# Convolution, SiLU, squares and row stores on pairs of 256-token blocks, with the middle tap on ScalarE, in a bidirectional gated-delta kernel on eight cores

## The chip, the cores and the metric

The kernel runs on the 8 cores of one Trainium2 chip. Every core does the same program on its own data, and no core waits for another. The time is the device time of the slowest core, in microseconds; less is better.

## What is computed

One layer of an encoder over 2048 tokens of width 1024. Of the reference this is what matters here:

```python
h = rmsnorm(x, norm_w[l])
proj = h @ w_in[l]                      # u_p | z_p | q | k | v | z_d | beta and decay logits
y_pool = pool_mixer(u_p, ...) * silu(z_p)          # centred windows of 2, 4, 8, 16 tokens
qkv = lax.conv_general_dilated(qkv, conv_w, ...)   # depthwise, 5 taps, 2 tokens to each side
qkv = jax.nn.silu(qkv)
q, k, v = jnp.split(qkv, 3, axis=-1)               # 8 heads of 128
o_f = gated_delta_chunked(q, k, v, g[:, :, 0], beta[:, :, 0])
o_b = fl(gated_delta_chunked(fl(q), fl(k), fl(v), fl(g[:, :, 1]), fl(beta[:, :, 1])))
o = rmsnorm(o_f + o_b, head_norm_w) * silu(z_d)
x = x + jnp.concatenate([y_pool, o], -1) @ w_out[l]
```

`gated_delta_chunked` normalises q and k (x / sqrt(sum of squares + eps)) and then carries a state of 128 x 128 per head from chunk to chunk; `fl` turns the order of the tokens round. At the end the rows are normalised once more.

## The kernel before, in words

**Who does what.** Core c puts out its own 256 tokens. It needs the state that the forward scan has at their start and the one that the backward scan has at their end, so it also runs the scans over the 7 other blocks of 256 tokens: c blocks forward, 7 - c backward (the "state" blocks 0 to 6). Block 7, `OWN_B`, is its own. `core_tokens` lays the tokens of the blocks out in the order in which they are scanned, and the taps of the convolution are stored once per block, reversed for a backward block.

**Units.** A unit is one head of q, k or v (128 channels) for one block: 24 matmuls of 128 x 128 by 260 tokens (256 and a halo of 2 on each side), since each float32 operand is split into a high and a low part and three of the four products are taken (`multiply_unit`). Own-block units take 272 columns, the halo of the pool windows. `plan` lists the units so that one weight tile serves two blocks (four for the first v units). A weight tile is loaded by SP, split by ScalarE (`w_hi`, L219) and GpSimd (`w_lo`, L225).

**What happens to a unit.** ScalarE copies the product from its PSUM bank to a row (L438 in the first stage, L1538 in the second); VectorE makes the five taps on it, one multiplication (L263) and four multiply-adds (L261), each waiting for the one before; ScalarE takes SiLU in place (L442, L1544), and for k and q also squares into another tile (L447, L1552), whose sums TensorE takes against a column of ones (L556, L1613); a DMA stores the rows to `kvq_rows`. The own block is stored a second time with its tokens turned (L1557).

**The stages.** `stage_first` goes in rounds. Round r normalises block r (ScalarE squares L411 and root L420, VectorE reductions L621, reciprocal L630 and 8 scalings L633, ScalarE and GpSimd the two parts `x_hi` L432 and `x_lo` L507) and works through the units that `rounds` gives it, six a round from round 2 to 7, and 27 in the last, where the gate tables are also made. Each engine's program is written out in this order, and each engine takes its instructions strictly in order; semaphores (`unit_ps`, `evacuated`, `tap`, `silu_done`, `sq_done`, `sums_done`, `stored`) connect them. There are 3 rows, 4 accumulators, 2 square tiles and 4 PSUM banks. `stage_beside` runs 13 steps of the scan of the state blocks and multiplies 72 more units beside them: `spread` divides their matmuls over 13 positions a step, and `calm_places` puts convolution, SiLU and store of a unit at the next of the positions `CALM`, one after another. Here there are 3 rows, 5 accumulators and 2 banks. `stage_own` runs the last 6 steps with the pool and gate units, and `stage_output` the output projection.

**State.** During the scan over the 14 chunks of state blocks `scan_state` adds the state, times 1 or 0 (`save`), to a second one after every block (L1257), so that each core keeps the one at its turn.

## Time and profile before

| what | value |
|---|---|
| time, median of 3 runs (range) | 1153.81 us (1148.51 to 1160.99) |
| the profiled execution | 1162.57 us |
| its span on the slowest core, core 7 | 1160.8 us |
| spans of the eight cores | 1132.1 to 1160.8 us |
| PE busy, share of the span | 86% |
| DVE (VectorE) busy | 71% |
| ACT (ScalarE) busy | 49% |
| POOL (GpSimd) busy | 44% |

The profile is of one execution, 8.8 us above the median of the runs. PE is TensorE's matmuls, whose busy time is modelled, so that a share near 100% isn't TensorE at its peak. The first stage ends at about 340 us, the second at 849 us, the own stage at 1085 us of core 7. "PEclk" is the share of the full TensorE clock that was granted.

### The profile page before, as it was taken

How to read it: one execution, taken by the hardware profiler on the slowest of the kernel's cores; microseconds unless marked ns; L12 is line 12 of the kernel's file. 1: busy time of each engine (PE TensorE's matmuls, PEld its weight loads, DVE VectorE, ACT ScalarE, POOL GpSimd, SP SyncE). 2: the span in 40 equal slices, each digit the busy share in tenths (PEclk: the TensorE clock that was granted, in tenths of full speed). 3: DMA queues.
4: the chain of work that ended last, by engine and by line, in shares of the span. 5: the costliest groups of instructions: out<-in, count | busy, mean ns of one | idle time of the engine just before them, and what ended most of it. 6: DMA issues, size and time to landing. Idle time of an engine off the chain costs nothing. (4 is left out here: it accounts for less than half of the span.)

```text
span 1160.8 us, 22030 instructions; the slowest of 8 cores (1132.1 to 1160.8 us)
## 1 busy us (share of the span) xinstructions
PE 994.1 (86%) x8110; PEld 925.9 (80%) x8110; DVE 821.8 (71%) x1631; ACT 573.7 (49%) x1285; POOL 506.3 (44%) x713
## 2 busy tenths in 40 slices
PE   0698888897958699988999998999778997999897
PEld 0497777787958699988899887988767897999775
DVE  3899999978955587778777886587855552443583
ACT  2344554443334375546665666466434543533652
...
GB/s 236 110 109 88 99 118 82 65 74 59 88 123 104 183 141 112 137 172 164 122 115 158 178 160 146 162 185 134 120 202 140 125 167 155 161 65 63 215 201 56
DMA packets 175994, 153.66 MB, mean 132 GB/s; under 512 B 56064, under 2 KB 143504, under 8 KB 174736
## 3 DMA queue, kind: packets, MB, share of 16 engines
...
q14 instruction: 41, 0.34, 0.1%
...
## 5 line engine op out<-in xcount | busy, mean ns | idle before, releaser
L225 POOL TENSOR_TENSOR w_lo<-w_raw,w_hi 128x1024 fp32r<-128x1024 f32 x88 | 213.0, 2423 | 349.7 <-ACT w_hi L219 348.0
L261 DVE SCALAR_TENSOR_TENSOR be_acc<-own_raw,vecs_sb,be_acc 128x256 f32<-128x256 f32 x288 | 195.2, 678 | 10.3
L261 DVE SCALAR_TENSOR_TENSOR fi_acc<-fi_row,vecs_sb,fi_acc 128x256 f32<-128x256 f32 x256 | 164.7, 643 | 9.1
L246 PE MATMUL bank<-fi_x_hi,w_hi 128*128 128x260 f32 x512 | 155.0, 303 | 5.1 <-POOL fi_x_lo L507 5.1
L246 PE MATMUL bank<-fi_x_lo,w_hi 128*128 128x260 f32 x512 | 150.5, 294 | 0.0
L246 PE MATMUL bank<-fi_x_hi,w_lo 128*128 128x260 f32 x512 | 150.5, 294 | 0.0
L246 PE MATMUL bank<-x_late_hi,w_hi 128*128 128x260 f32 x384 | 115.6, 301 | 21.6 <-PEq L347 11.1
L246 PE MATMUL bank<-x_own_hi,w_hi 128*128 128x272 f32 (+1 forms) x384 | 117.4, 306 | 7.0 <-POOL w_lo L225 7.0
L246 PE MATMUL bank<-x_own_lo,w_hi 128*128 128x272 f32 (+1 forms) x384 | 117.2, 305 | 0.0
L219 ACT ACTIVATE w_hi<-w_raw 128x1024 fp32r<-128x1024 f32 x88 | 93.0, 1057 | 48.7 <-DMA w_raw<-in_w_tiles 48.6
L246 PE MATMUL bank<-x_own_hi,w_lo 128*128 128x272 f32 (+1 forms) x384 | 116.6, 304 | 0.0
L246 PE MATMUL bank<-x_late_lo,w_hi 128*128 128x260 f32 x384 | 114.3, 298 | 0.0
L246 PE MATMUL bank<-x_late_hi,w_lo 128*128 128x260 f32 x384 | 114.0, 297 | 0.0
L246 PEld LDWEIGHTS bank<-fi_x_hi,w_hi 128*128 128x128 f32 x512 | 103.1, 201 | 6.6 <-issue 5.9
L246 PEld LDWEIGHTS bank<-fi_x_lo,w_hi 128*128 128x128 f32 x512 | 103.1, 201 | 0.2
L246 PEld LDWEIGHTS bank<-fi_x_hi,w_lo 128*128 128x128 f32 x512 | 102.7, 201 | 0.0
L246 PEld LDWEIGHTS bank<-x_late_hi,w_hi 128*128 128x128 f32 x384 | 75.6, 197 | 23.5 <-issue 11.3
L1379 POOL TENSOR_TENSOR sc_t_blocks<-sc_t_blocks,sc_product 64x14 f32<-64x14 f32 (+6 forms) x252 | 81.0, 322 | 19.7
L442 ACT ACTIVATE fi_acc<-fi_acc 128x256 f32<-128x256 f32 x64 | 26.7, 417 | 127.2 <-DVE fi_acc L261 127.1
L1377 POOL TENSOR_TENSOR sc_product<-sc_l_blocks,sc_t_blocks 64x14 f32<-64x14 f32 (+6 forms) x252 | 75.5, 300 | 18.7
L246 PEld LDWEIGHTS bank<-x_own_hi,w_hi 128*128 128x128 f32 x384 | 75.9, 198 | 9.4 <-POOL w_lo L225 8.1
L1369 POOL TENSOR_SCALAR sc_t_blocks<-sc_l_blocks 64x256 f32<-64x256 f32 x18 | 20.5, 1137 | 144.2 <-DMA sc_l_blocks<-l_rows 144.2
...
## 6 DMA issues: line engine op xcount, KB each, us to landing
...
kvq_rows<-be_acc ACTq DMA_DIRECT2D x69, 128.0 KB, 3.3
kvq_rows<-fi_acc SPq DMA_DIRECT2D x64, 128.0 KB, 2.0
```

The lines of the kernel that those rows point to most:

```text
L219: act.activation(sh.w_hi[weight_slot(t)][:, :, :], sh.w_raw[raw_slot(t)][:, :, :], ACT.Copy).then_inc(sh.w_hi_done, 1)
L225: pool.tensor_tensor(sh.w_lo[weight_slot(t)][:, :, :], sh.w_raw[raw_slot(t)][:, :, :], sh.w_hi[weight_slot(t)][:, :, :].bitcast(F32), ALU. ...
L246: last = pe.matmul(bank[:, 0:width], w[:, k, :], v[:, k, part], start=(m == 0), stop=(m == 3 * KT - 1))
L261: dve.scalar_tensor_tensor(acc, src, w, acc, ALU.mult, ALU.add).then_inc(sh.tap, 1)
L442: act.activation(acc[u % NACC][:, :], acc[u % NACC][:, :], ACT.Silu).then_inc(silu_done, 1)
L1369: chained(pool.tensor_scalar(t[:, :, :], l_turned[:, :, :].rearrange("q s c -> q c s"), -1.0, None, ALU.mult))
L1377: chained(pool.tensor_tensor(product, l_turned[:, s, s + 1:SUB].unsqueeze(2).broadcast_to(shape), t[:, s, 0:s].unsqueeze(1).broadcast_to(s ...
L1379: chained(pool.tensor_tensor(t[:, s + 1:SUB, 0:s], t[:, s + 1:SUB, 0:s], product, ALU.subtract))
```

## The change

The blocks are ordered so that two neighbours, 0 and 1, 2 and 3, 4 and 5, 6 and the own one, are scanned in one direction: `passes` starts with the direction whose number of blocks is even, and the own block continues the second. The taps are thus stored once per pair, and one instruction can do both blocks of a pair. For half of the cores the whole order of the own block is turned (`own_token`), and the output rows are put back in place by the caller.

- `GROUPS`: units of one head in the two blocks of a pair form a group; the 8 q units are groups of one. 64 units of the first stage are 32 groups, 72 of the second are 40.
- The copy to the row is followed by `centre_tap` on ScalarE: it multiplies the product in PSUM by the middle tap and writes the accumulator. VectorE makes the other four taps, each over both blocks (128 x 512).
- SiLU, squares and the store are one instruction for a group (the turned store of the own block stays by itself). Rows are now 2 of double width, accumulators 3 of double width, squares 1 in the first stage.
- The waits for a free accumulator (its store landed, its squares taken) move from VectorE's first tap to ScalarE's middle tap.
- Own q, k and v units take 260 columns instead of 272. The state is saved after 3 blocks instead of 7, and the pool windows take one more multiply-add for each of 8 units.

```diff
+GROUPS = []
+for u, x in enumerate(UNITS[:N_BESIDE]):
+    if x.kind != "q" and x.block % 2:
+        GROUPS[-1] += (u,)
+    else:
+        GROUPS.append((u,))
...
+def centre_tap(act, sh, u, bank, acc):
+
+    x = UNITS[u]
+    act.activation(acc, bank[:, HALO:HALO + OWN], ACT.Copy, scale=sh.conv(x.block, HALO, CONV_TILE[x.kind] + x.h)
+                   ).then_inc(sh.evacuated, 1)
...
+def convolve(dve, sh, g, row, acc):
+
+    units = GROUPS[g]
+    x, n_units = UNITS[units[0]], len(units)
+    dve.wait_ge(sh.evacuated, units[-1] + 1)
+    for n, tap in enumerate(OTHER_TAPS):
         if n:
-            dve.wait_ge(sh.tap, u * CONV_K + n)
-            dve.scalar_tensor_tensor(acc, src, w, acc, ALU.mult, ALU.add).then_inc(sh.tap, 1)
-        else:
-            dve.tensor_scalar(acc, src, w, None, ALU.mult).then_inc(sh.tap, 1)
+            dve.wait_ge(sh.tap, g * N_TAPS + n)
+        dve.scalar_tensor_tensor(acc[:, 0:n_units, :], row[:, 0:n_units, tap:tap + OWN],
+                                 sh.conv(x.block, tap, CONV_TILE[x.kind] + x.h), acc[:, 0:n_units, :],
+                                 ALU.mult, ALU.add).then_inc(sh.tap, 1)
...
-        NROW, NACC = 3, 4
+        NROW, NACC = 2, 3
...
                 def evacuate(u):
+                    g = GROUP_OF[u]
+                    half = GROUPS[g].index(u)
                     act.wait_ge(sh.unit_ps, u + 1)
-                    if u >= NROW:
-                        act.wait_ge(sh.tap, (u - NROW + 1) * CONV_K)
-                    act.activation(row[u % NROW][:, :], sh.ps[u % NPROJ][:, 0:BW], ACT.Copy).then_inc(sh.evacuated, 1)
...
+                    if g >= NROW and half == 0:
+                        act.wait_ge(sh.tap, (g - NROW + 1) * N_TAPS)
+                    act.activation(row[g % NROW][:, half, :], sh.ps[u % NPROJ][:, 0:BW], ACT.Copy)
+                    if g >= NACC and half == 0:
+                        act.wait_ge(stored[g % NACC], g // NACC * 16)
+                        if g - NACC in key_of:
+                            act.wait_ge(sq_done, key_of[g - NACC] + 1)
+                    centre_tap(act, sh, u, sh.ps[u % NPROJ], acc[g % NACC][:, half, :])
...
-                        if u:
-                            silu(u - 1)
+                        if u == GROUPS[GROUP_OF[u]][0] and GROUP_OF[u]:
+                            silu(GROUP_OF[u] - 1)
...
     first_unit, n_units, n_steps = N_FIRST, N_BESIDE - N_FIRST, len(STEPS_FIRST)
     reached, ends = spread(n_units, [FIRST_SHARE] + [10] * (n_steps - 1))
-    NROW, NACC, NTURN = 3, 5, 4
+    NROW, NACC, NTURN = 2, 3, 4
```

Names in the rows below begin with fi_ for tiles of the first stage, be_ for those of the second and sc_ for the scan's; the semaphores that a row waits for stand in brackets.

**The order on ScalarE, first stage, in a round of six units.** Before, the copy of a unit (L438) is followed by SiLU and squares of the unit before it; this is the round from its first unit's copy on.

```order
L438 ACTIVATE fi_row<-bank 128x260 [waits tap,unit_ps]
L219 ACTIVATE w_hi<-w_raw 128x1024 [waits unit_ps,w_in0]
L442 ACT_TABLE_LOAD
L442 ACTIVATE fi_acc<-fi_acc 128x256 [waits tap]
L447 ACTIVATE fi_sq<-fi_acc 128x256 [waits fi_sums_done,fi_silu_done]
L438 ACTIVATE fi_row<-bank 128x260 [waits tap,unit_ps]
L442 ACTIVATE fi_acc<-fi_acc 128x256 [waits tap]
L447 ACTIVATE fi_sq<-fi_acc 128x256 [waits fi_sums_done,fi_silu_done]
L438 ACTIVATE fi_row<-bank 128x260 [waits tap,unit_ps]
L219 ACTIVATE w_hi<-w_raw 128x1024 [waits unit_ps,w_in0]
```

After the change, in the same round from its third unit's copy on (L494 is the copy, L290 the middle tap, L247 the high part of a weight, L503 SiLU, L508 squares, L486 the high part of a block):

```order
L494 ACTIVATE fi_row<-bank 128x260 [waits unit_ps]
L290 ACTIVATE fi_acc<-bank,vecs_sb 128x256
L247 ACTIVATE w_hi<-w_raw 128x1024 [waits unit_ps,w_in0]
L494 ACTIVATE fi_row<-bank 128x260 [waits tap,unit_ps]
L290 ACTIVATE fi_acc<-bank,vecs_sb 128x256 [waits fi_sq_done,fi_stored2]
L503 ACTIVATE fi_acc<-fi_acc 128x512 [waits tap]
L508 ACTIVATE fi_sq<-fi_acc 128x512 [waits fi_sums_done,fi_silu_done]
L494 ACTIVATE fi_row<-bank 128x260 [waits unit_ps]
L290 ACTIVATE fi_acc<-bank,vecs_sb 128x256
L247 ACTIVATE w_hi<-w_raw 128x1024 [waits unit_ps,w_in0]
L486 ACTIVATE x_late_hi<-fi_x_raw 128x8x260 [waits fi_x_ht]
```

SiLU and squares of a pair now stand between the first and the second half of the next pair, so the second half, for which that pair's taps on VectorE wait, is copied only when the pair before it has been convolved.

**The order on VectorE in such a round.** Before (L630 reciprocal, L633 scalings, L621 reductions):

```order
L630 RECIPROCAL fi_rstd<-fi_root 128x260 [waits fi_x_ht,fi_x_root]
L633 SCALAR_TENSOR_TENSOR fi_x_raw<-fi_x_raw,vecs_sb,fi_rstd 128x260 [waits fi_x_rstd]
L633 SCALAR_TENSOR_TENSOR fi_x_raw<-fi_x_raw,vecs_sb,fi_rstd 128x260 x7
L263 TENSOR_SCALAR fi_acc<-fi_row,vecs_sb 128x256 [waits evacuated,fi_sq_done,fi_stored3]
L261 SCALAR_TENSOR_TENSOR fi_acc<-fi_row,vecs_sb,fi_acc 128x256 [waits tap] x4
L263 TENSOR_SCALAR fi_acc<-fi_row,vecs_sb 128x256 [waits evacuated,fi_sq_done,fi_stored0]
L261 SCALAR_TENSOR_TENSOR fi_acc<-fi_row,vecs_sb,fi_acc 128x256 [waits tap] x4
L621 TENSOR_REDUCE fi_ss<-fi_squares 128x260 [waits fi_x_ps,fi_x_sq] x2
L263 TENSOR_SCALAR fi_acc<-fi_row,vecs_sb 128x256 [waits evacuated,fi_sq_done,fi_stored1]
L261 SCALAR_TENSOR_TENSOR fi_acc<-fi_row,vecs_sb,fi_acc 128x256 [waits tap] x4
```

After (L692, L695 and L683 are the same three, L302 the taps of a pair):

```order
L692 RECIPROCAL fi_root<-fi_root 128x260 [waits fi_x_ht,fi_x_root]
L695 SCALAR_TENSOR_TENSOR fi_x_raw<-fi_x_raw,vecs_sb,fi_root 128x260 [waits fi_x_rstd]
L695 SCALAR_TENSOR_TENSOR fi_x_raw<-fi_x_raw,vecs_sb,fi_root 128x260 x7
L302 SCALAR_TENSOR_TENSOR fi_acc<-fi_row,vecs_sb,fi_acc 128x512 [waits evacuated]
L302 SCALAR_TENSOR_TENSOR fi_acc<-fi_row,vecs_sb,fi_acc 128x512 [waits tap] x3
L683 TENSOR_REDUCE fi_ss<-fi_squares 128x260 [waits fi_x_ps,fi_x_sq] x2
L302 SCALAR_TENSOR_TENSOR fi_acc<-fi_row,vecs_sb,fi_acc 128x512 [waits evacuated]
L302 SCALAR_TENSOR_TENSOR fi_acc<-fi_row,vecs_sb,fi_acc 128x512 [waits tap] x3
L302 SCALAR_TENSOR_TENSOR fi_acc<-fi_row,vecs_sb,fi_acc 128x512 [waits evacuated]
```

Six units of one and four instructions have become three pairs of four, and the reductions stand between the first and the second pair.

**The order on ScalarE in the second stage, about position 11 of step 0.** Before (L1544 SiLU, L1552 squares, L1496 the store, L1538 a unit's copy):

```order
L1552 ACTIVATE be_sq<-be_acc 128x256 [waits be_silu_done]
L1496 DMA kvq_rows<-be_acc 128x2x128 [waits be_silu_done]
L1538 ACTIVATE own_raw<-bank 128x260 [waits tap,unit_ps]
L1544 ACTIVATE be_acc<-be_acc 128x256 [waits tap]
L1552 ACTIVATE be_sq<-be_acc 128x256 [waits be_silu_done]
L1544 ACTIVATE be_acc<-be_acc 128x256 [waits tap]
```

After (L1627, L1635, L1571 and L1613 are the same four, L290 the middle tap):

```order
L1627 ACTIVATE be_acc<-be_acc 128x512 [waits tap]
L1635 ACTIVATE be_sq<-be_acc 128x512 [waits be_silu_done]
L1571 DMA kvq_rows<-be_acc 128x4x128 [waits be_silu_done]
L1613 ACTIVATE own_raw<-bank 128x260 [waits tap,unit_ps]
L290 ACTIVATE be_acc<-bank,vecs_sb 128x256 [waits be_sq_done,be_stored0]
L1627 ACTIVATE be_acc<-be_acc 128x512 [waits tap]
```

The copy of a pair's first half is followed by a middle tap that waits for the store of the pair three before it (`be_stored0`), which stands one row ahead of the copy here.

## Rows read from the trace of the kernel before

**Rows 1.** Spans and granted clocks of two cores, one on each die.

```profile
core 0: 1143.3 us, clock 0.938
...
core 7: 1160.8 us, clock 0.910
```

**Rows 2.** Windows of core 7: length, busy us (instructions) by engine, PEclk, DMA share, GB/s.

```profile
60.00:239.00 179.00, 156.72 (x1085) 140.65 (x1084) 169.23 (x232) 87.47 (x151) 65.23 (x22) 0.91 0.31 94
...
402.00:835.00 433.00, 403.86 (x3804) 385.40 (x3800) 336.41 (x767) 261.44 (x669) 242.41 (x425) 0.98 0.52 147
849.00:1085.00 236.00, 214.98 (x1879) 205.22 (x1878) 104.21 (x280) 99.27 (x262) 118.70 (x193) 0.87 0.44 128
119.30:151.30 32.00, 26.92 (x193) 24.15 (x192) 30.70 (x42) 16.59 (x30) 12.17 (x4) 0.95 0.37 118
```

**Rows 3.** Timeline of VectorE: start, length, instruction (idle before it).

```profile
49.32 6.24 DVE L261 SCALAR_TENSOR_TENSOR fi_acc<-fi_row,vecs_sb,fi_acc 128x256 f32<-128x256 f32 x4
...
121.15 5.38 DVE L633 SCALAR_TENSOR_TENSOR fi_x_raw<-fi_x_raw,vecs_sb,fi_rstd 128x260 f32<-128x260 f32 x8
...
126.83 2.05 DVE L261 SCALAR_TENSOR_TENSOR fi_acc<-fi_row,vecs_sb,fi_acc 128x256 f32<-128x256 f32 x4
...
131.15 3.86 DVE L621 TENSOR_REDUCE fi_ss<-fi_squares 128x260 f32<-128x1040 f32 x2
...
142.13 6.44 DVE L261 SCALAR_TENSOR_TENSOR fi_acc<-fi_row,vecs_sb,fi_acc 128x256 f32<-128x256 f32 x4
...
151.30 1.78 DVE L630 RECIPROCAL fi_rstd<-fi_root 128x260 f32<-128x260 f32 x1 [0.37 <-ACT fi_root L420]
```

**Rows 4.** Timeline of ScalarE in the same round.

```profile
129.69 0.37 ACT L438 ACTIVATE fi_row<-bank 128x260 f32<-128x260 f32 x1
129.95 1.05 ACT L219 ACTIVATE w_hi<-w_raw 128x1024 fp32r<-128x1024 f32 x1
...
140.50 1.93 ACT L432 ACTIVATE x_late_hi<-fi_x_raw 128x2080 fp32r<-128x2080 f32 x1
...
148.61 0.42 ACT L442 ACTIVATE fi_acc<-fi_acc 128x256 f32<-128x256 f32 x1 [5.92 <-DVE fi_acc L261]
...
149.49 1.28 ACT L420 ACT_TABLE_LOAD   x1
150.79 0.48 ACT L420 ACTIVATE fi_root<-bank,fi_eps 128x260 f32<-128x260 f32 x1
```

**Rows 5.** Timeline of GpSimd in the same round.

```profile
131.08 2.42 POOL L225 TENSOR_TENSOR w_lo<-w_raw,w_hi 128x1024 fp32r<-128x1024 f32 x1 [5.63 <-ACT w_hi L219]
139.54 2.40 POOL L225 TENSOR_TENSOR w_lo<-w_raw,w_hi 128x1024 fp32r<-128x1024 f32 x1 [6.04 <-ACT w_hi L219]
142.58 4.67 POOL L507 TENSOR_TENSOR x_late_lo<-fi_x_raw,x_late_hi 128x2080 fp32r<-128x2080 f32 x1 [0.63 <-ACT x_late_hi L432]
```

**Rows 6.** Durations of two lines of VectorE, ns min/median/max.

```profile
L261 DVE SCALAR_TENSOR_TENSOR fi_acc<-fi_row,vecs_sb,fi_acc x256: 483/485/4882, 49.3 to 336.8; 128x256 f32<-128x256 f32 x128
...
L1257 DVE SCALAR_TENSOR_TENSOR sc_state<-sc_state,cores_sb x14: 740/744/1109, 474.8 to 943.0; 128x512 f32<-128x512 f32 x14
```

**Rows 7.** Waits of TensorE from 402 to 835 us: total, times, longest.

```profile
PE bank L948 <- DVE sc_r L1238: 10.2, 7, 1.9
...
PE bank L1000 <- DVE sc_lt_pack L1271: 4.0, 5, 0.9
PE bank L1045 <- DVE sc_m_both L1288: 3.6, 5, 1.1
PE bank L1000 <- DMA sc_x_odd<-x_rows: 2.5, 3, 1.1
```

**Rows 8.** Groups by form: busy, mean ns, idle before.

```profile
L246 PE MATMUL bank<-x_late_lo,w_hi 128*128 128x260 f32 x384 | 114.3, 298 | 0.0
...
L246 PE MATMUL bank<-x_own_lo,w_hi 128*128 128x272 f32 x256 | 78.1, 305 | 0.0
```

**Rows 9.** The page on DMA issues: KB each, median us to landing.

```profile
kvq_rows<-be_acc ACTq DMA_DIRECT2D x69, 128.0 KB, 3.3
```

316 lines of the change are left out of this document (173 added, 143 removed).

## The prediction

> **What bounds the kernel now.** I read the spans and clocks, then the windows by stage, then for each stage what its busiest engine does in one period, and last who waits. The profiled execution took 1162.57 us, 1.8 more than the span of core 7 [rows 1]. The sum is made against it; the median of the runs, 1153.81, lies 8.76 lower, and the same change is put on it. Core 7 had a granted clock of 0.87 from 849 to 1085 us [rows 2], and 0.910 over the span where core 0 had 0.938 [rows 1]: part of the distance between the dies is clock, and the change doesn't touch it.
>
> First stage, 60 to 239 us: VectorE is busy 169.2 of 179 us, TensorE 156.7 [rows 2]. One round of six units, from 119.3 to 151.3 us, is the period: VectorE 30.7 of 32.0 us, TensorE 26.9, ScalarE 16.6 [rows 2]. VectorE sets it, and the reader should see of what the 32.0 us are made [rows 3]: reciprocal 1.8, scalings 5.4, reductions 3.9, six convolutions. An undisturbed convolution is the row of four multiply-adds, 2.05, plus its first tap, together one per 2.35 (four such rows stand 2.35 apart in the round). 6 x 2.35 is 14.1. The remaining 7 or so are single instructions that wait for GpSimd: the row at 142.13 has the same four multiply-adds in 6.44 us, 4.4 more, and beside it GpSimd makes a part of a block in 4.67 [rows 5]. A multiply-add on two SBUF tiles that comes while a large GpSimd instruction runs ends only behind it; the longest took 4882 ns where the median is 485 [rows 6].
>
> Second stage, 402 to 835 us: TensorE is busy 403.9 of 433, VectorE 336.4 [rows 2]. TensorE sets it, and what it waits for is mostly VectorE: 10.2 + 4.0 + 3.6 = 17.8 us in 17 waits, against 2.5 for the DMA of the inverted blocks [rows 7]. The own stage is TensorE's too: 215.0 of 236, VectorE 104.2 [rows 2].
>
> **The change in the first stage.** On VectorE a tap on a pair is 128 x 512. Its nearest row is L1257, the same operation on 128 x 512 in 744 ns [rows 6]; four of them with 0.04 between are 3.1 us for two units, where 4.7 went before. So 3 x (4.7 - 3.1) = 4.8 us of work leave a round. Does the period get shorter by this? Here the order decides. ScalarE's second copy of a pair comes behind SiLU and squares of the pair before, and these wait for that pair's taps. VectorE thus can't work ahead: taps of B, then SiLU and squares of B on ScalarE, then copy and middle tap, and only then taps of C. I follow the chain from the reciprocal on, times in us, with SiLU and squares on 512 elements at 0.63 + 0.03 each (between 0.42 for 256 and 1.05 for 1024, [rows 4]), copy and middle tap at 0.27 apart (L438 to L219, [rows 4]) and 0.1 to signal:
> - Reciprocal and scalings with their wait for GpSimd end at 7.1, as before (119.34 to 126.45). Taps of A: 10.2. Reductions: 14.1 [rows 3].
> - Meanwhile ScalarE does SiLU and squares of A (to 11.6), copy and middle tap (12.2), the high part of a weight, 1.05 (13.2). GpSimd's low part, 2.40 [rows 5], runs to 15.7. Before, this one lay beside the reductions, which don't wait for GpSimd; now B's first tap does, to 16.2. Taps of B end at 18.6.
> - SiLU and squares of B 19.9, copy, middle tap and signal 20.6. C's first two taps end at 22.1. High part of a weight to 21.6, high part of the block, 1.93 [rows 4], to 23.6; low parts on GpSimd 21.7 to 24.1 and to 28.8. C's third tap waits for the one (24.6), its fourth for the other (29.4).
> - Nothing is left for VectorE: SiLU and squares 30.7, table load 1.28 and root 0.48 [rows 4]: the next reciprocal is at 32.5. Before, the sixth convolution lay beside these.
>
> So a round takes 32.5 instead of 32.0. The 4.8 us are given back: 7.1 behind GpSimd in the taps of B and C where 6.5 stood before, 2.0 ahead of C, and 3.1 at the end where VectorE was idle for 0.4. TensorE, 26.9, fits. For four rounds that is +2. The round before them gains: unit 0's taps, 6.24 us at 49.32 with GpSimd beside them [rows 3], now come with unit 1's, behind the next scalings; by the same chain the reciprocal at 87.4 comes 2.5 earlier. The last round, where five convolutions ahead of the gate chain become three pairs (11.8 to 9.3 us), -1.5. Together **-2.0**. The bounds: with every tap clear of GpSimd (7.1 less) a round is bounded by TensorE's 26.9, 5 less each; with a weight that lands late on top (it is needed 0.7 us after it is due) up to 1.5 more each. I take the chain, since each of its links is a row.
>
> ScalarE pays 64 middle taps in this stage, some 0.27 each, and saves on the pairs; it has 15.4 us of a round free. The middle tap's price has no row of its own: L438, 0.37 [rows 4], is the same form without a scale, and even at 0.37 the chain grows by 0.1 a copy. The waits for store and squares of the pair three before are met by a whole round.
>
> By the Trainium skill ("VectorE: DVE Perf Modes", the section on the TRN2 errata) a float32 operation on two tensors takes (N + 151) / 0.96 ns, 691 at 512, where the row has 744; by the Trainium skill's figure a round would be 0.6 us shorter, an estimate, and the row is what I used.
>
> **The change in the second stage.** TensorE: 24 own units x 24 matmuls take 260 instead of 272 columns. The rows differ by 305 - 298 = 7 ns, the other two operands' by about 5, so 576 x 6 ns = **-3.5** [rows 8]. VectorE: the convolutions fall from 72 x (0.35 + 4 x 0.485) = 165 us undisturbed to 32 x 4 x 0.744 + 8 x 4 x 0.485 = 111, and eight savings of the state at 0.74 go. About half of TensorE's 17.8 us for VectorE should go with a third of its load: **-9** (bounds 0 and -18). ScalarE: 72 middle taps at 0.27 are +19 us, pairs give back 7 + 3, and 32 fewer store issues do the rest; but the first middle tap of a pair now waits for the store of the pair three before, 3.3 us after its issue [rows 9], twice that if a pair's 256 KB take double. At four places store and copy stand next to each other (steps 0, 8, 9, 10), with matmuls of 2 to 4 us between. Behind it on ScalarE wait the weight's high part and the scan's exponentials, and TensorE behind those: **+2.5** (0 to 13). TensorE's waits for squares, and the two ends of stages, stay.
>
> **Own stage and output.** Eight more multiply-adds of 0.485 where VectorE is half idle [rows 2]: **+0.5** at most. Six of the 14 state savings, and the one at the turn to the own block, were not waited for. The output stage reads its squares from another tile: nothing.
>
> Sum: -2.0 - 3.5 - 9 + 2.5 + 0.5 = -11.5, so 1151.1 for such an execution and **1142** against the median.
>
> **Rival: the work saved on VectorE reaches the span.** VectorE is the busiest engine of the first stage, and it loses 4.8 us a round; if ScalarE's order doesn't hold it back, five rounds give 24 and the last round some 5, and in the second stage up to 18 instead of 9, with 3.5: -47 or so, 1108. For it speaks the window [rows 2]; against it the chain above, in which VectorE idles 5 us a round. The same section of the Trainium skill has the rule that would lead here: part of an instruction's cost is fixed, so fewer and longer ones are faster. The trace agrees on the price of one (485 for 256, 744 for 512), which isn't the span.
>
> **Rival between:** the same with GpSimd's instructions missing about half of the taps: 2.5 a round, -13 more than the forecast, 1128.
>
> **Rival: slower, by GpSimd's inversion.** The small blocks are inverted in 28 short instructions a step on GpSimd, which take turns with VectorE's taps. A tap now holds for 744 instead of 485 ns. If eight taps of a step lie beside the inversion, it ends 8 x 0.26 = 2.1 us later, over 12 steps 25. It decides when the DMA of the inverted blocks is what TensorE waits for last; three waits of 2.5 us in 433 say that three steps have no slack there [rows 7]. With the gain of 9 lost as well, 1142 + 25 + 9 less what slack covers, some 1170. Against: there are fewer taps, 4 for what were 10 instructions.
>
> **Chances.** A measurement of this kernel tells about 1% from no change. Forecast (1133 to 1152) 0.55, between 0.17, the full gain 0.13, slower 0.15. That the change doesn't do what it says I leave out, as the order shows it. The forecast lies on the border of 1% (1142.3), half of it beyond: faster 0.27 + 0.17 + 0.13 = 0.57, less some for a median that moves by 0.5% of itself: 0.52; slower by over 1% 0.14; the same 0.34. The range takes in the full gain's near side and the slower case's: 1112 to 1164; the forecast's own is 1133 to 1152.
>
> **What would show it.** In the profile after: reciprocals 32 to 33 us apart in the first stage with VectorE idle about 5 us of each, waiting for ScalarE's middle tap and root; 512-wide taps of 744 ns, and some of 2.5 and 4.9 us; the first stage ending at 336 to 340 us; TensorE's waits for VectorE from 402 to 835 near 9 us, and no long wait of ScalarE at a middle tap for a store. The prediction is wrong if the reciprocals come 27 us apart (then GpSimd or ScalarE don't do what the chain says), if L1000's counterpart waits for the inverted blocks in most steps, or if another die is granted less clock, as from 849 us here.

## The result and the profile after

The changed kernel takes 1165.13 us (median of 20 runs, 1159.66 to 1208.71), the kernel before beside it on the same chips 1156.86 (20 runs). The ratio of their runs is 1.0068, 95% interval 1.0046 to 1.0090: slower by 0.7%, some 8 us, where 11.5 less were forecast. In some executions one die is granted visibly less clock than the other (0.79 in the one of 1208.71 us): the ratios leave these out, and stages are compared by the mean over the eight cores, or where that hides something by cores with the same clock.

The cores after, as in [rows 1]:

```profile
core 0: 1170.7 us, clock 0.910
...
core 7: 1148.4 us, clock 0.931
```

Windows of core 7 after, as in [rows 2]; the last one is a round from reciprocal to reciprocal:

```profile
60.00:239.00 179.00, 152.86 (x1045) 136.62 (x1044) 146.04 (x124) 93.22 (x151) 65.88 (x22) 0.90 0.28 91
402.00:835.00 433.00, 404.43 (x3766) 387.36 (x3765) 254.42 (x585) 276.18 (x685) 246.69 (x423) 0.96 0.53 149
849.00:1085.00 236.00, 208.26 (x1908) 198.65 (x1909) 109.27 (x292) 109.81 (x281) 117.94 (x193) 0.93 0.47 141
...
119.20:152.30 33.10, 28.67 (x193) 25.62 (x193) 27.61 (x23) 17.59 (x29) 12.62 (x4) 0.90 0.36 120
```

VectorE did lose the work: 336 to 254 us in the second stage, 169 to 146 in the first, 30.7 to 27.6 in a round. But the round is 33.1 us long, not 32.0, and in 433 us of the second stage TensorE is as busy as before. The profiled execution took 1172.46 us, 7.3 above the median, as the one before was 5.7 above its own. To see where the time went I cut each core's trace into stages, at VectorE's reciprocals (one per round) and at ScalarE's first and last copy of a product in each stage. Means of the eight cores, us:

| stage | before | after | difference | forecast |
|---|---|---|---|---|
| start to the fourth reciprocal | 86.2 | 85.8 | -0.4 | -2.5 |
| the four full rounds | 127.8 | 132.4 | +4.6 | +2 |
| the last round, gate tables | 116.6 | 118.6 | +2.0 | -1.5 |
| turn to the second stage | 20.3 | 20.5 | +0.2 | 0 |
| second stage | 480.6 | 485.3 | +4.7 | -10 |
| own stage | 243.2 | 244.5 | +1.3 | +0.5 |
| output | 70.5 | 68.9 | -1.6 | 0 |

In the last round before, cores 4 and 5 were granted a clock of 0.77, the other six 0.92 to 0.94. These six took 114.4 us for it and the same six after, at 0.91, 118.6, so that the change there is nearer to +4.2.

**A round after.** VectorE in the round of [rows 3], core 7:

```profile
119.21 1.78 DVE L692 RECIPROCAL fi_root<-fi_root 128x260 f32<-128x260 f32 x1 [3.15 <-ACT fi_root L474]
121.02 5.41 DVE L695 SCALAR_TENSOR_TENSOR fi_x_raw<-fi_x_raw,vecs_sb,fi_root 128x260 f32<-128x260 f32 x8
126.35 3.10 DVE L302 SCALAR_TENSOR_TENSOR fi_acc<-fi_row,vecs_sb,fi_acc 128x512 f32<-128x512 f32 x4
129.37 3.84 DVE L683 TENSOR_REDUCE fi_ss<-fi_squares 128x260 f32<-128x1040 f32 x2
133.13 4.62 DVE L302 SCALAR_TENSOR_TENSOR fi_acc<-fi_row,vecs_sb,fi_acc 128x512 f32<-128x512 f32 x4
139.75 9.43 DVE L302 SCALAR_TENSOR_TENSOR fi_acc<-fi_row,vecs_sb,fi_acc 128x512 f32<-128x512 f32 x4 [2.00 <-ACT fi_acc L290]
152.32 1.78 DVE L692 RECIPROCAL fi_root<-fi_root 128x260 f32<-128x260 f32 x1 [3.15 <-ACT fi_root L474]
```

ScalarE and GpSimd around the third pair, as in [rows 4, 5]:

```profile
137.78 0.63 ACT L503 ACTIVATE fi_acc<-fi_acc 128x512 f32<-128x512 f32 x1 [4.77 <-DVE fi_acc L302]
138.45 0.63 ACT L508 ACTIVATE fi_sq<-fi_acc 128x512 f32<-128x512 f32 x1
138.98 0.37 ACT L494 ACTIVATE fi_row<-bank 128x260 f32<-128x260 f32 x1
139.25 0.47 ACT L290 ACTIVATE fi_acc<-bank,vecs_sb 128x256 f32<-128x256 f32 x1
139.61 1.06 ACT L247 ACTIVATE w_hi<-w_raw 128x1024 fp32r<-128x1024 f32 x1
140.56 1.94 ACT L486 ACTIVATE x_late_hi<-fi_x_raw 128x2080 fp32r<-128x2080 f32 x1
```

```profile
140.74 2.78 POOL L253 TENSOR_TENSOR w_lo<-w_raw,w_hi 128x1024 fp32r<-128x1024 f32 x1 [5.90 <-ACT w_hi L247]
143.49 5.14 POOL L568 TENSOR_TENSOR x_late_lo<-fi_x_raw,x_late_hi 128x2080 fp32r<-128x2080 f32 x1
```

The reader should see three things. The first pair's four taps, clear of GpSimd, take 3.10 us. The third pair's take 9.43: they start 2.00 us late, since ScalarE does SiLU and squares of the pair before between the two copies of this one, and then run into GpSimd's two instructions, which start at that moment because the copy, `w_hi` and `x_late_hi` stand in one row on ScalarE. And nothing is left for VectorE behind them: 3.15 us idle until the root. Over the first stage the taps after, as in [rows 6], have a median near the 744 ns of L1257 and a longest of 5 us, behind the low part of a block:

```profile
L302 DVE SCALAR_TENSOR_TENSOR fi_acc<-fi_row,vecs_sb,fi_acc x128: 733/752/5065, 57.9 to 340.9; 128x512 f32<-128x512 f32 x128
```

**The second stage after.** TensorE's waits, core 7, as in [rows 7] (total, times, longest):

```profile
PE bank L1063 <- DMA sc_x_odd<-x_rows: 8.1, 4, 2.3
PE bank L282 <- POOL w_lo L253: 5.8, 2, 5.1
PE bank L1108 <- DVE sc_m_both L1346: 4.0, 3, 2.0
PE bank L1011 <- DVE sc_r L1301: 3.1, 3, 1.8
PE bank L1063 <- DVE sc_lt_pack L1329: 2.7, 3, 1.1
PE bank L1001 <- ACT sc_vp L1281: 2.4, 3, 1.2
PE bank L1108 <- ACT sc_x_turned L1220: 2.3, 2, 1.6
```

The waits for VectorE fell from 17.8 to 9.8 us, about as forecast; the one for the DMA of the inverted blocks rose from 2.5 to 8.1 and one for the turned blocks came. Over the whole stage and eight cores (means): VectorE 16.2 to 9.9, inverted blocks 10.6 to 17.2, ScalarE 3.4 to 6.6, `w_lo` 9.0 to 9.7; in sum 39.2 to 43.4, so that these waits make 4.2 of the stage's 4.7 us. Of the 10.6 most is one wait of each core at the stage's beginning. Between 402 and 835 us a core has none to three such waits before and four to eight after.

I followed the inverted blocks back, step by step (means of steps 3 to 13 and eight cores, us). In each step SyncE stores the scaled blocks (`l_rows`) and loads them back, GpSimd inverts them, and SyncE stores the inverted ones and loads them for TensorE (`x_odd`). "Way" is from VectorE's last scaled block (`sc_lt`) to the issue of `x_odd`:

| kernel | `l_rows` issued | until landed | to the inversion | inversion | to `x_odd` | way | TensorE's wait for `x_odd` | stage |
|---|---|---|---|---|---|---|---|---|
| before | 0.28 | 4.63 | 4.05 | 14.90 | 5.43 | 29.3 | 10.6 | 480.6 |
| after | 0.80 | 5.67 | 3.83 | 15.46 | 5.72 | 31.5 | 17.2 | 485.3 |
| e5, single units | 0.35 | 5.50 | 3.91 | 14.72 | 5.64 | 30.1 | 8.8 | 475.4 |
| e6, taps halved | 0.36 | 3.94 | 3.96 | 14.31 | 5.40 | 28.0 | 7.3 | 492.8 |
| e7, `l_rows` first | 0.47 | 4.68 | 4.31 | 15.48 | 5.62 | 30.6 | 15.4 | 482.9 |
| e13, taps by unit | 0.30 | 5.01 | 3.94 | 14.80 | 5.58 | 29.6 | 11.7 | 480.8 |

The way is 2.2 us longer in the mean of these steps (from 0.2 shorter to 4.6 longer by step), and the waits at its end grew by 6.7 us in the whole stage: most steps had slack for most of it. The 2.2 are 1.6 in the store (0.5 until it is issued, 1.0 until it has landed), 0.6 in the inversion and 0.3 behind it, less 0.2 in the load.

### The profile page after: what moved, and what is told of

It reads as the page before. It is cut to its first block and busy times, and to the rows that moved or that the text cites. A ratio compares the mean times of both kernels' runs of the same rounds, so it can differ in the third digit from the quotient of the medians.

```text
span 1170.7 us, 21422 instructions; the slowest of 8 cores (1143.9 to 1170.7 us)
## 1 busy us (share of the span) xinstructions
PE 991.4 (85%) x8110; PEld 923.5 (79%) x8110; DVE 699.2 (60%) x1235; ACT 606.4 (52%) x1325; POOL 518.1 (44%) x713
## 5 line engine op out<-in xcount | busy, mean ns | idle before, releaser
L253 POOL TENSOR_TENSOR w_lo<-w_raw,w_hi 128x1024 fp32r<-128x1024 f32 x88 | 219.2, 2494 | 364.0 <-ACT w_hi L247 362.5
L302 DVE SCALAR_TENSOR_TENSOR fi_acc<-fi_row,vecs_sb,fi_acc 128x512 f32<-128x512 f32 x128 | 151.7, 1185 | 49.1 <-ACT fi_acc L290 45.6
L302 DVE SCALAR_TENSOR_TENSOR be_acc<-own_raw,vecs_sb,be_acc 128x512 f32<-128x512 f32 (+1 forms) x160 | 149.4, 934 | 35.3 <-ACT be_acc L290 31.0
L282 PE MATMUL bank<-x_late_hi,w_hi 128*128 128x260 f32 x384 | 116.6, 304 | 22.5 <-POOL w_lo L253 12.2
L282 PE MATMUL bank<-x_own_lo,w_hi 128*128 128x260 f32 (+2 forms) x384 | 117.8, 307 | 0.0
L282 PE MATMUL bank<-x_own_hi,w_hi 128*128 128x260 f32 (+2 forms) x384 | 117.2, 305 | 0.5 <-POOL w_lo L253 0.5
L282 PE MATMUL bank<-x_own_hi,w_lo 128*128 128x260 f32 (+2 forms) x384 | 117.1, 305 | 0.0
L247 ACT ACTIVATE w_hi<-w_raw 128x1024 fp32r<-128x1024 f32 x88 | 93.4, 1061 | 32.7 <-DMA w_raw<-in_w_tiles 32.6
L1435 POOL TENSOR_TENSOR sc_product<-sc_l_blocks,sc_t_blocks 64x14 f32<-64x14 f32 (+6 forms) x252 | 78.5, 312 | 18.7
L282 PEld LDWEIGHTS bank<-x_own_lo,w_hi 128*128 128x128 f32 x384 | 77.7, 202 | 1.6
```

What stands on the lines that cost most here:

```text
L247: act.activation(sh.w_hi[weight_slot(t)][:, :, :], sh.w_raw[raw_slot(t)][:, :, :], ACT.Copy).then_inc(sh.w_hi_done, 1)
L253: pool.tensor_tensor(sh.w_lo[weight_slot(t)][:, :, :], sh.w_raw[raw_slot(t)][:, :, :], sh.w_hi[weight_slot(t)][:, :, :].bitcast(F32), ALU. ...
L282: last = pe.matmul(bank[:, 0:width], w[:, k, :], v[:, k, part], start=(m == 0), stop=(m == 3 * KT - 1))
L302: dve.scalar_tensor_tensor(acc[:, 0:n_units, :], row[:, 0:n_units, tap:tap + OWN], sh.conv(x.block, tap, CONV_TILE[x.kind] + x.h), acc[:, ...
L1435: chained(pool.tensor_tensor(product, l_turned[:, s, s + 1:SUB].unsqueeze(2).broadcast_to(shape), t[:, s, 0:s].unsqueeze(1).broadcast_to(s ...
```

## The experiments

All ran five rounds beside the kernel before; "rounds" are the four full rounds of the first stage, "second" the second stage, both means of eight cores of the profiled run. Ratios are to the kernel before, with 95% intervals.

| run | what differs from the changed kernel | median us | ratio | rounds | second |
|---|---|---|---|---|---|
| (after) | | 1165.13 | 1.0068 (1.0046 to 1.0090) | 132.4 | 485.3 |
| e1 | SiLU behind the second copy, first stage | 1153.03 | 0.9953 (0.9919 to 0.9986) | 121.1 | 486.5 |
| e2 | low part of a block in 8 pieces | 1147.59 | 0.9921 (0.9896 to 0.9947) | 118.5 | 484.5 |
| e3 | single units in the first stage | 1148.48 | 0.9922 (0.9888 to 0.9955) | 119.1 | 486.5 |
| e4 | single units in the second stage | 1155.99 | 1.0000 (0.9968 to 1.0031) | 132.4 | 475.9 |
| e5 | single units in both | 1142.78 | 0.9826 (0.9779 to 0.9874) | 119.7 | 475.4 |
| e6 | taps of the second stage in halves | 1174.72 | 1.0121 (1.0090 to 1.0152) | 132.4 | 492.8 |
| e7 | `l_rows` ahead of v | 1158.89 | 0.9998 (0.9968 to 1.0027) | 132.3 | 482.9 |
| e8 | 272 columns | 1164.77 | 1.0013 (0.9980 to 1.0046) | 132.4 | 483.1 |
| e9 | e1 + e2 + e4 | 1149.91 | 0.9926 (0.9883 to 0.9969) | 121.2 | 478.3 |
| e10 | e5 + e2 | 1126.50 | 0.9714 (0.9680 to 0.9748) | 107.5 | 477.2 |
| e11 | e10 + weights' low parts in 4 pieces | 1142.80 | 0.9852 (0.9809 to 0.9895) | 107.0 | 490.8 |
| e12 | the kernel before + e2 | 1147.31 | 0.9926 (0.9873 to 0.9979) | 121.1 | 482.4 |
| e13 | taps by unit, second stage | 1156.62 | 0.9972 (0.9949 to 0.9995) | 132.4 | 480.8 |
| e14 | middle tap on VectorE, second stage | 1165.78 | 1.0064 (1.0038 to 1.0089) | 132.4 | 485.1 |

How large a difference has to be can be read from kernels whose second stage is the same: 480.6 and 482.4 us (before, e12), 484.5 to 486.5 (after, e1, e2, e3), 475.4 to 478.3 (e4, e5, e9, e10). Less than 3 us says nothing, and the three groups stand apart. Half a point between two ratios says nothing either: e8 adds work to the changed kernel and came out at 1.0013.

The eight executions of e5 go from 1129 to 1153 us, and the profiled one is the shortest of them. Its full rounds and its second stage agree with those of e3 and e4, so they are used below.

### The first stage: ScalarE's order, GpSimd's length, or the pair

**e1.** ScalarE's order alone.

```diff
-                        if u == GROUPS[GROUP_OF[u]][0] and GROUP_OF[u]:
+                        if u == GROUPS[GROUP_OF[u]][-1] and GROUP_OF[u]:
                             silu(GROUP_OF[u] - 1)
```

> One line of the changed kernel: in the first stage ScalarE does SiLU and squares of the pair before behind the second copy of a pair, not between its two copies. Theory of ScalarE's order: in the changed kernel a round takes 33.1 us, with 2.0 in which VectorE waits for a middle tap and 3.2 in which it waits for the root; in this order VectorE has the third pair's rows early, does its taps before GpSimd's low part of the block runs, and a round falls to what TensorE and ScalarE allow, 27 to 29 us: 4 to 6 us in each of four rounds and some in the rounds beside them, 20 to 28 us in all, 1137 to 1145. Rival, GpSimd alone: the taps wait for the low parts wherever they stand, the round stays at 32 to 33 us and the time within 4 us of the changed kernel's 1165.

Measured: a round 30.3 us instead of 33.1, and 1.1 points of the ratio (hundredths of the time before), 13 us. The order is a cause, but half of what was expected of it came. The third pair on core 1, and the four rounds of cores 1 and 7:

```profile
132.70 9.39 DVE L302 SCALAR_TENSOR_TENSOR fi_acc<-fi_row,vecs_sb,fi_acc 128x512 f32<-128x512 f32 x4 [0.72 <-ACT fi_acc L290]
142.29 1.78 DVE L692 RECIPROCAL fi_root<-fi_root 128x260 f32<-128x260 f32 x1 [0.20 <-ACT fi_root L474]
```

```profile
85.50:201.10 115.60, 105.76 (x762) 94.56 (x761) 106.21 (x92) 71.05 (x113) 50.42 (x16) 0.96 0.35 111
82.90:210.40 127.50, 121.30 (x765) 108.52 (x764) 112.40 (x92) 71.08 (x113) 51.50 (x16) 0.78 0.30 99
```

The waits ahead of the taps and of the root fell from 2.00 and 3.15 us to 0.72 and 0.20. The taps still take 9.39 us behind GpSimd, which the expectation had taken for avoided. And a round now depends on TensorE's clock: 28.9 us on the cores with 0.96, 30.8 with 0.89, 31.9 with 0.78. In the changed kernel's order it doesn't: in e8 cores 4 and 5 had 0.81 in these rounds and took 33.1 us like the others.

**e2.** GpSimd's long instruction alone.

```diff
-                    pool.tensor_tensor(lo, raw(b)[:, :, :], hi.bitcast(F32), ALU.subtract).then_inc(x_ready, 1)
+                    for k in range(KT):
+                        last = pool.tensor_tensor(lo[:, k, :], raw(b)[:, k, :], hi.bitcast(F32)[:, k, :], ALU.subtract)
+                    last.then_inc(x_ready, 1)
```

> The changed kernel with GpSimd's low part of a block in the first stage made in 8 instructions of one eighth instead of one of 4.7 to 5.2 us; ScalarE's order as in the changed kernel. Theory of GpSimd's long instruction: the last tap of the third pair waits for an eighth and not for the whole, ends at about 25 instead of 30.0 us after the reciprocal, and a round takes 28 to 29 us instead of 33.1: some 16 to 20 us less in all, 1145 to 1149. Rival: the part of the block is what the next units need, and in pieces it ends later (each piece with its own start and turns with the taps), so a round falls by less than 2 us and TensorE waits for the low part.

Measured: 29.6 us a round, a little over the 28 to 29 expected, and 1.5 points, 17 us, the theory's size. VectorE's third pair and GpSimd beside it, core 7:

```profile
136.60 5.49 DVE L302 SCALAR_TENSOR_TENSOR fi_acc<-fi_row,vecs_sb,fi_acc 128x512 f32<-128x512 f32 x4 [2.00 <-ACT fi_acc L290]
145.25 1.78 DVE L694 RECIPROCAL fi_root<-fi_root 128x260 f32<-128x260 f32 x1 [3.16 <-ACT fi_root L474]
```

```profile
137.59 2.81 POOL L253 TENSOR_TENSOR w_lo<-w_raw,w_hi 128x1024 fp32r<-128x1024 f32 x1 [5.90 <-ACT w_hi L247]
140.36 6.59 POOL L569 TENSOR_TENSOR x_late_lo<-fi_x_raw,x_late_hi 128x260 fp32r<-128x260 f32 x8
```

The taps take 5.49 us, not 9.43; the waits ahead of them and behind them stand as they were. The pieces together take 6.59 us, more than the 5.14 of the whole, and nobody waits for that. The Trainium skill ("SBUF — State Buffer", the section on who interferes with whom) says that a VectorE instruction with two inputs in SBUF and a GpSimd instruction that reads SBUF exclude each other for the whole instruction. By that rule the trace agrees: the wait went with the length of GpSimd's instruction, and the reductions, with one input, took 3.86 us at 131.15 before, beside `w_lo` from 131.08 on [rows 3, 5], and 3.84 in the changed kernel, where `w_lo` overlaps them by 0.8 us only.

**e3.** In the first stage each unit has its own taps, SiLU, squares and store (three rows, four accumulators, as before), the middle tap stays on ScalarE.

```diff
-    if x.kind != "q" and x.block % 2:
+    if x.kind != "q" and x.block % 2 and u >= N_FIRST:
         GROUPS[-1] += (u,)
```

> Only the second stage keeps pairs: in the first stage the four taps, SiLU, squares and the store are of one unit each, in the order of the kernel before, with the middle tap on ScalarE. If the pairs are what costs the first stage 33.1 us a round and 2.9 more at the squares of the last round, a round takes at most 32 us (before: 31.95) and the time is 5 to 9 us under the changed kernel's. If the middle tap on ScalarE costs it, a round stays at 33.

Measured: 29.8 us a round, 17 us in all where 5 to 9 were expected. Not only is the pairs' loss gone, the round is 2.2 us under that of the kernel before. So of the change's two parts in this stage the middle tap on ScalarE gains 8.7 us in four rounds, and the pairs, with all that changes with them (rows, accumulators, the order on ScalarE), cost 13.3.

**e9.** Pairs with both cures, and single units in the second stage (the diffs of e1, e2 and, below, e4).

> Pairs in the first stage with both cures (SiLU and squares behind the second copy, GpSimd's low part of a block in 8 pieces), single units in the second. If the pair itself is good for the first stage once nothing holds it back, a round takes what TensorE needs, 27 to 28 us (with single units 29.8), and the time is 10 us under that of single units everywhere: some 1132. Rival: what bounds a round is then ScalarE's chain of root, squares of a block, and copies, or TensorE, and a round stays at 28.5 to 29.5; the time is within 4 us of 1143.

Measured: 30.3 us a round and 1149.91 us. Both lie beyond even the rival's 28.5 to 29.5 and 1139 to 1147, but its mechanism is there: VectorE no longer sets the round. The two cures don't add. In a round of 30.8 us on core 3 there is a ring. TensorE waits 2.4 us for the squares of the last pair that was convolved. From then on it is busy without a break, 22 us, until the product after whose copy ScalarE loads its table and takes the root; copy, table, root and what ScalarE does from there to the pair's squares are the other 8.8. This round on core 3:

```profile
119.90:150.70 30.80, 28.30 (x192) 25.46 (x192) 23.83 (x23) 17.88 (x30) 13.71 (x12) 0.89 0.43 135
```

Behind each of the four waits of 2.4 us the granted clock was 0.50 for 6.8 us.

**e5.** No pairs at all: e3 and e4 together.

```diff
-    if x.kind != "q" and x.block % 2:
-        GROUPS[-1] += (u,)
-    else:
-        GROUPS.append((u,))
+    GROUPS.append((u,))
```

> No pairs at all: what is left of the change is the middle tap on ScalarE, the 260 columns of the own units and the blocks' new order. If the costs of the pairs in the two stages are apart from each other, the stages take what they took alone: 119 us for four rounds (before 127.8, changed 132.4) and 476 for the second stage (before 480.6, changed 485.3), so some 9 + 5 + 2 = 16 us under the kernel before and 24 to 27 under the changed one, 1138 to 1142. If the gain of the one is given back in the other, 1148 or more.

Measured: 1142.78, just above the range, ratio 0.9826, 2.4 points under the changed kernel, and the stages as each had alone (119.7 and 475.4). The last round fell too, 118.6 to 114.0. This is the change's middle tap and columns without its pairs: 1.7% faster than before (1.3 to 2.2).

**e10.** e5 and the pieces of e2 (both diffs above).

> Single units in both stages, middle tap on ScalarE, GpSimd's low part of a block in 8 pieces. Taps of 485 ns wait for GpSimd as those of 744 do: where the third pair lost 5 us to the long instruction, a unit's row of taps loses up to 4.4; a round should fall from 29.8 to 27.5 to 28.5 us, 6 to 9 us in all, some 1135. Rival: with single units the round of 29.8 us is bounded by something else than that wait, and stays within 0.5 us.

Measured: 1126.50, ratio 0.9714, the fastest of all: 2.9% under the kernel before. It is more than was expected, 26.9 us a round for 27.5 to 28.5. A round of core 7:

```profile
113.00:139.80 26.80, 25.28 (x192) 22.56 (x192) 26.12 (x37) 18.56 (x35) 14.05 (x12) 1.00 0.39 108
```

VectorE is busy 26.1 of 26.8 us, TensorE 25.3; in the round of [rows 2] VectorE had 30.7 of 32.0. There is little left for either to wait for. Part of the gain over e9 and e5 is clock: in these rounds five cores were granted 1.00 and the others 0.97 to 0.98, where e5 had 0.91 to 0.94 and e9 0.89 to 0.93. TensorE is busy 25.6 us of a round in the mean, where it was 27.9 in e9. On core 7 it waits 0.8 to 1.4 us a round for squares, and behind one of these four waits the clock was 0.50, for 3.4 us. How much of the 3.4 us a round between e9 and e10 comes by the clock was not taken apart.

**e12.** The pieces in the kernel before (the diff of e2).

> The kernel before, with GpSimd's low part of a block in 8 pieces and nothing else. VectorE is busy 30.7 of 32.0 us of a round there, some 7 of them waits for GpSimd inside its instructions. If the long instruction's share of these (4.4) is given back, a round falls from 31.95 to some 28 to 29, 12 to 16 us in all, 1145. Rival: VectorE's shorter instructions take turns with GpSimd's pieces and wait as long in sum; a round falls by less than 1 us.

Measured: 30.3 instead of 31.95 us a round where 28 to 29 were expected, 6.7 in the four, and 0.7% in all, some 9 us of the expected 12 to 16. The pieces aren't free: 839 and 888 ns in the mean, where an eighth of 4.67 us [rows 5] is 584:

```profile
L508 POOL TENSOR_TENSOR fi_x_lo<-fi_x_raw,fi_x_hi 128x260 fp32r<-128x260 f32 x32 | 25.7, 839 | 4.6 <-ACT fi_x_hi L432 4.5
L508 POOL TENSOR_TENSOR x_late_lo<-fi_x_raw,x_late_hi 128x260 fp32r<-128x260 f32 x24 | 20.5, 888 | 1.8 <-ACT x_late_hi L432 1.8
```

**e11.** The weights' low parts in pieces as well, in all stages.

```diff
+    for k in range(0, KT, 2):
+        last = pool.tensor_tensor(sh.w_lo[weight_slot(t)][:, k:k + 2, :], sh.w_raw[raw_slot(t)][:, k:k + 2, :],
+                                  sh.w_hi[weight_slot(t)][:, k:k + 2, :].bitcast(F32), ALU.subtract)
```

> The same with the low parts of the weights in four pieces of a quarter (2.4 us as one), in all stages. If VectorE's waits behind these cost anything, a round falls further, by up to 2 us, and the second stage by 2 to 4 us. Rival: a weight's low part is then later, as VectorE's taps come between its pieces, and TensorE waits for it: the second stage is 2 to 6 us longer.

Measured: the rival's direction, at more than twice its size. Rounds hardly change (107.0 against 107.5), the second stage is 13.6 us longer than in e10, with 22.5 us of waits for the inverted blocks (10.9 in e10) and 14.0 for `w_lo` (10.9). In pieces the weights' low parts hold GpSimd for 127 us of the stage instead of 94. The way to the inverted blocks is 32.5 us instead of 30.3, of which the inversion itself has only 0.3 (15.0 for 14.7); most of the rest lies in the store of the scaled blocks, issued later and landing later. Why that is so was not tested.

### The second stage: which part of the pair costs it

**e4.** Single units in the second stage (three rows, five accumulators).

```diff
-    if x.kind != "q" and x.block % 2:
+    if x.kind != "q" and x.block % 2 and u < N_FIRST:
         GROUPS[-1] += (u,)
...
-    NROW, NACC, NTURN = 2, 3, 4
+    NROW, NACC, NTURN = 3, 5, 4
```

> Only the first stage keeps pairs: in the second stage the four taps, SiLU, squares and stores are of one unit each, with the middle tap on ScalarE and 260 columns. Theory of the inversion and its DMAs (taps of 744 ns and stores of 256 KB make the way from the scaled blocks to the inverted ones 35.2 us instead of 33.3 a step): the way falls back to about 33.5, TensorE's waits for the inverted blocks from 17 to 10 us, and the second stage from 485 to 476 to 480 us. Rival, the middle tap on ScalarE is what delays the step: the stage stays at 484 to 487.

Measured: 475.9 us, the lower end of the 476 to 480 expected; the inversion 14.74 and TensorE's wait for the inverted blocks 11.9 us. The pairs cost this stage 9.4 us; without them the change would have gained 4.7 of the 10 forecast.

**e6.** Pairs, each tap in two instructions.

```diff
-        dve.scalar_tensor_tensor(acc[:, 0:n_units, :], row[:, 0:n_units, tap:tap + OWN],
+        for at in halves:
+            last = dve.scalar_tensor_tensor(acc[:, at, :], row[:, at, tap:tap + OWN],
```

> The changed kernel; in the second stage alone each tap of a pair is issued as two instructions of 256 elements, one behind the other; copies, SiLU, squares and stores stay on pairs. Theory of the long tap: what holds GpSimd's short instructions up is the 744 ns of one tap; with 485 ns the inversion takes 14.9 instead of 15.5 us, the waits for inverted blocks fall from 17 to about 12, and the second stage from 485 to about 480, though VectorE has 29 us more to do. Rival, the pair as a unit of order (eight taps in a row behind the second copy, whatever their length, hold up VectorE's scaled blocks and the SyncE queue behind): the inversion stays at 15.4 or more and the stage at 485 to 489.

Measured: both theories were half right. The inversion fell to 14.31 us and the wait for inverted blocks from 17.2 to 7.3, so the long tap is what holds GpSimd's short instructions up. But the stage rose to 492.8. TensorE's waits on core 7:

```profile
PE bank L1066 <- DMA sc_x_odd<-x_rows: 8.9, 1, 8.9
PE bank L1111 <- DVE sc_m_both L1349: 7.7, 5, 2.8
PE bank L1066 <- DVE sc_lt_pack L1332: 7.5, 7, 2.0
...
PE bank L1700 <- ACT be_sq L1638: 4.3, 2, 2.4
PE bank L1102 <- DVE sc_m_last L1341: 3.2, 2, 2.0
```

Eight taps in one row keep VectorE 3.9 us from what TensorE waits for next (`m_both`, `lt_pack`, `m_last`): these rose from 7.5 to 17.9 us in the mean of the cores, and the waits for squares from 1.6 to 5.4. With long taps it is the inversion, with short ones VectorE's answers.

**e13.** Pairs, but VectorE does each unit's taps at that unit's own place.

```diff
-                        for g in convolved[i, q]:
-                            conv(g)
+                        for j in convolved_units[i, q]:
+                            conv(j)
```

> The changed kernel; in the second stage VectorE does the four taps of a pair's first unit at that unit's own place in the step and those of the second at its own, each 256 wide; copies, SiLU, squares and stores stay on pairs. If the block of taps behind the second copy (3.0 us in long ones, 3.9 in short ones) is what the pair costs the second stage, the stage falls from 485 to what single units take, 475 to 478, and the inversion from 15.5 to 14.8 us. Rival: ScalarE's part of the pair (SiLU and squares at the pair's end, 256 KB stores) costs it, and the stage stays at 482 to 487 with TensorE's waits for ScalarE where they are.

Measured: ratio 0.9972, a point under the changed kernel, and the inversion 14.80, as expected. The stage is 480.8 in the mean, but cores 4 and 5 had a clock of 0.82 and 0.83 from 360 to 600 us; the other six have 477.3, where the changed kernel has 485. TensorE's waits on core 3, ahead those of the changed kernel, behind those of e13:

```profile
PE bank L1063 <- DMA sc_x_odd<-x_rows: 9.2, 4, 3.4
...
PE bank L1108 <- DVE sc_m_both L1346: 4.3, 3, 2.3
...
PE bank L1108 <- ACT sc_x_turned L1220: 2.3, 2, 1.6
```

```profile
PE bank L1063 <- DVE sc_lt_pack L1329: 3.7, 5, 1.1
...
PE bank L1108 <- ACT sc_x_turned L1220: 2.3, 2, 1.6
PE bank L1108 <- DVE sc_m_both L1346: 1.8, 3, 1.2
PE bank L1063 <- DMA sc_x_odd<-x_rows: 1.1, 1, 1.1
```

The wait for the inverted blocks is down from 9.2 to 1.1 us on this core, and from 17.2 to 11.7 in the mean of the eight over the whole stage, with SiLU, squares and 256 KB stores still on pairs, and the waits for ScalarE stand. Rows and accumulators are those of the changed kernel too. So it is VectorE's block of taps, 744 ns each and all behind the second copy, and not ScalarE's part of the pair.

**e7.** SyncE's order of issue: the stores of `sc_lt` ahead of the loads of v.

```diff
-    if is_step(n):
-        for d in range(2):
...
+    if is_step(n) and not is_step(e):
+        load_v()
     fill(0)
...
             sp.dma_start(sh.l_rows[e % 2][lane_heads(d), 0:P * P].rearrange("u (p c) -> p u c", c=P), sc.lt[e % 2][d][:, :, :]
                          ).then_inc(sc.lt_stored[d], 16)
+        if is_step(n):
+            load_v()
```

> The changed kernel; in each step SyncE issues the two stores of the scaled blocks ahead of the two loads of v (256 KB each), which stand ahead of them now. Theory of the queue: the stores land in 5.7 us instead of 4.6 because VectorE has the blocks done earlier and they go right behind those loads; issued first, they land in 4.0 to 4.6, the inversion starts 1 to 1.5 us earlier in a step, and TensorE's waits for inverted blocks fall from 17 us to 8 to 12, the second stage from 485 to about 477 to 480. Rival: v then comes late, and TensorE or ScalarE waits for it as long; or the stores are as slow for another reason, and the stage stays within 2 us of 485.

Measured: the stores land in 4.7 instead of 5.7 us, as the theory says, but the load behind them then takes 0.5 more (4.31 against 3.83), and of 2.2 us on the way 0.9 are gained. The waits for the inverted blocks stay at 15.4 us, where 8 to 12 were expected, and the stage is 2.4 us shorter, which can't be told from nothing. The ratio is 0.7 points under the changed kernel's, hardly more than e8's. The queue is thus shown to be a part of the longer way; what that part is worth in time is not.

**e8.** 272 columns, row and middle tap read from column 6 on.

```diff
-    pad = {"u": PAD, "z": 0}.get(x.kind, HALO)
-    return slice(PAD - pad, PAD + OWN + pad)
+    if x.kind == "z":
+        return slice(PAD, PAD + OWN)
+    return slice(0, OW)
```

> The changed kernel with 272 instead of 260 columns in the 576 matmuls of the 24 own units of the second stage. By the columns' worth in the forecast (6 ns each) the second stage takes 3.5 us more, 488 to 489 instead of 485; if these units lie where TensorE waits for something else, less than 1.5 us.

Measured: 483.1 us, no more than with 260, where 488 to 489 were expected. The matmuls of the same operands, e8 and then the changed kernel, core 7:

```profile
L283 PE MATMUL bank<-x_own_lo,w_hi 128*128 128x272 f32 x256 | 77.1, 301 | 0.0
```

```profile
L282 PE MATMUL bank<-x_own_lo,w_hi 128*128 128x260 f32 x192 | 57.4, 299 | 0.0
```

2 ns apart, where I had taken 7 from two different operands.

**e14.** The middle tap back on VectorE in the second stage, pairs kept.

```diff
+        dve.tensor_scalar(acc[:, 0:n_units, :], row[:, 0:n_units, HALO:HALO + OWN],
+                          sh.conv(x.block, HALO, CONV_TILE[x.kind] + x.h), None, ALU.mult).then_inc(sh.centre, 1)
...
-                    centre_tap(act, sh, u, sc.Z[j % 2], acc[g % NACC][:, half, :])
```

> The changed kernel; in the second stage the middle tap is VectorE's again, a first multiplication 512 wide of about 0.5 us on the pair, and ScalarE makes the copy alone; taps, SiLU, squares and stores stay on pairs. If ScalarE's middle tap delays the step (TensorE waits for it at the turned blocks and the scaled v, 5 us in the changed kernel against 1 before), these waits fall to 1 to 2 us and the stage to 480 to 483. Rival: taking the tap from VectorE is a gain in the second stage also with pairs, as the four taps become five in one row and end later; the stage rises to 487 to 491.

Measured: neither. The stage stays at 485.1. TensorE's waits for ScalarE fall, but only from 6.6 to 5.1 us (those for the turned blocks and the scaled v from 4.7 to 3.2). The one for the inverted blocks rises from 17.2 to 19.1, with a fifth instruction beside an inversion of 15.77 us, and those for VectorE from 9.9 to 13.0. In sum the middle tap's place makes no difference to this stage while the pairs stand.

## Why the prediction was wrong

11.5 us less were forecast for the profiled execution, and the stages came out 10.9 longer in the mean of the cores. Of the 22 us between the two, 14.7 lie in the second stage, 3.5 in the last round, 2.6 in the full rounds and 2.1 ahead of them.

**The full rounds: right mechanism, 0.6 us a round short.** The chain stood: 2.0 us for the third pair's rows forecast and 2.00 measured, 3.1 idle at the end and 3.15 measured. The round was to be 32.5 and is 33.1. The link that was mis-sized is GpSimd: I took 2.40 and 4.67 us from rows beside which VectorE had other work or taps of 256, and with taps of 512 beside them the same instructions took 2.78 and 5.14. That is 2.6 of the missing 22 us, and e2 and e1 showed both ingredients of the chain by taking one away at a time. The middle tap was undersized without harm: 0.27 us of ScalarE forecast, 0.36 from its start to that of the next instruction, in a stretch where ScalarE had time.

**The rounds around them: -2.5 and -1.5 forecast, -0.4 and +2.0 (or +4.2) measured.** The round ahead of the four did not gain (the third reciprocal came 5.8 us earlier, but the round behind it was 5.4 us longer). In the last round I counted the taps saved ahead of the gate chain and left out the wait that the order on ScalarE makes, though I had followed it through the full rounds: VectorE waits 33.0 us for middle taps there, in 14 waits, where it waited 6.8 for copies; TensorE waits 6.5 us for squares instead of 3.6 and 10.0 for the gate sums instead of 8.5. With single units (e5) the round is 114.0.

**The second stage: the step that failed.** It is "About half of TensorE's 17.8 us for VectorE should go with a third of its load: -9". Half of those waits did go on core 7, 8.0 us, and 6.3 in the mean. But the step booked these waits as time gained and took all other waits as unchanged. The taps as one block of four times 744 ns made the inversion 0.56 us longer, SyncE's stores were issued later and landed later, and the way to the inverted blocks became 2.2 us longer in all. So 6.7 us came back as waits for these, 3.2 as waits for ScalarE and 0.7 for `w_lo`. e4 and e13 took the block apart in two ways, and the stage fell by 9.4 and by about 8 us.

**Its smaller terms.** The 260 columns, -3.5: e8 shows none of it; by its rows it could be 576 x 2 ns = 1.2. ScalarE's waits for a store at a middle tap, +2.5: 1.8 us in the mean, and TensorE waited 0.2 for what was behind; what TensorE did wait for on ScalarE were the turned blocks and the scaled v, 4.7 us.

**The rivals.** Slower by GpSimd's inversion was the nearest, with a chance of 0.15: its mechanism is shown, at a quarter of its size (0.56 us a step for 2.1), with the store's part (1.6 us a step) that I had left out. Its sign, TensorE waiting for the inverted blocks in most steps, was seen in four to eight of the eleven or twelve steps between 402 and 835 us. What I had held against it, that there are fewer taps, was no reason: their number fell, but they came in a row of 3.0 us at one place. The full gain (1108) needed an order that lets VectorE work ahead. With pairs no run came near it; the fastest, e10 with 1126.50, has none.

**What the change is made of.** By stages: the middle tap on ScalarE, without pairs, gains 8.1 us in the four rounds and 5.2 in the second stage, the columns and the blocks' new order included. In the last round it is 1.9 on the six cores with like clocks (112.5 against 114.4), too little to tell. The pairs cost 12.7 in the rounds, 4.6 in the last one (6.1 on those six cores) and 9.9 in the second stage. Both are the differences of e5 to the kernels before and after, each from one execution; e3 and e4 give 8.7 and 4.7 for the one, 13.3 and 9.4 for the other.
